# Merging two down groups by column, and turning x by way of HBM instead of on TensorE

### Which function is being tuned?

```python
def conv_ffn(h, w_up, conv_w, conv_b, w_down):
    s = h.shape[1]
    up = h @ w_up                                   # 2048 -> 2 x 5632
    padded = jnp.pad(up, ((0, 0), (CONV_WIDTH - 1, 0), (0, 0)))
    conv = conv_b
    for j in range(CONV_WIDTH):
        conv = conv + padded[:, j:j + s] * conv_w[j]
    gate, val = conv[..., :D_FF], conv[..., D_FF:]
    return (jax.nn.silu(gate) * val) @ w_down       # 5632 -> 2048

def reference(x, ...):
    for i in range(DEPTH):                          # DEPTH = 2
        h = rms_norm(x, norm_mix_g[i])
        if i % 2 == 0:
            ...                                     # gated and pooled mixer
        else:
            p = h @ w_in_odd[o]
            q = p[..., :C_WIDTH].reshape(bsz, s, C_HEADS, C_HEAD_DIM)
            k = p[..., C_WIDTH:2 * C_WIDTH].reshape(bsz, s, C_HEADS, C_HEAD_DIM)
            v = p[..., 2 * C_WIDTH:3 * C_WIDTH].reshape(bsz, s, C_HEADS, C_HEAD_DIM)
            f_logit = (p[..., 3 * C_WIDTH:] + b_forget[o]).astype(jnp.float32)
            log_f = jax.nn.log_sigmoid(f_logit)
            att = forgetting_attention(q, k, v, log_f).reshape(bsz, s, C_WIDTH)
            mix = att @ w_out_odd[o]
        x = x + mix
        x = x + conv_ffn(rms_norm(x, norm_ffn_g[i]), w_up[i], conv_w[i], conv_b[i], w_down[i])
    return rms_norm(x, final_norm_g)
```

### What does the change do?

In layer 0 the last two down groups are merged by column: the eight pieces run in the order `LAST0` (group, column), and the two pieces of a column add up in the same PSUM bank, so x gets one addition per column instead of two. TensorE no longer turns x for the odd mixer. Instead each finished column of x is stored to a scratch tensor in HBM (`store_column`), fetched back with its 32x32 blocks already in place (`fetch_blocks`, runs of 32 floats), and VectorE turns within the blocks in one step per chunk (`turn_within_blocks`). All four chunks take this way; the last two are turned and split at the third and fourth step of the odd mixer (steps count the pieces, from 0).

```diff
 def build(nc, x_in, norm_mix_g, norm_ffn_g, final_norm_g, w_in_even, ln_v_g, ln_v_b, w_spatial,
           b_spatial, w_pool, pool_scale, w_out_even, w_in_odd, b_forget, w_out_odd, w_up, conv_w,
-          conv_b, w_down, out, c_dram):
+          conv_b, w_down, out, c_dram, x_dram):
     D = x_in.shape[2]
...
     N_OUT1 = N_MIX1 + 48
     N_END = N_FFN[1] + 12 * NG
+    LAST0 = [(0, 0), (0, 1), (0, 2), (1, 0), (1, 1), (1, 2), (0, 3), (1, 3)]
     OUT0_ORDER = [(c, q) for c in range(4) for q in (2, 3, 0, 1)]
...
     Q_MIX1 = 12 + 4 * NG
-    A_OUT0, A_FFN, A_OUT1 = 0, [4, 4 + 4 * NG + 4], 4 + 4 * NG
+    A_OUT0, A_FFN, A_OUT1 = 0, [4, 4 + 4 * (NG - 1) + 4], 4 + 4 * (NG - 1)
...
     GAIN = [0, 2 * KC, KC, 3 * KC]
-    X_READY = [0, A_OUT0, A_FFN[0] + 4 * (NG - 1), A_OUT1, A_FFN[1] + 4 * (NG - 1)]
+    X_READY = [0, A_OUT0, A_FFN[0] + 4 * (NG - 2), A_OUT1, A_FFN[1] + 4 * (NG - 1)]
     Q_READY = [0, Q_FFN[0], Q_MIX1, Q_FFN[1], Q_FFN[1] + 4 * NG]
...
     X_IN = x_in[0].rearrange("(t p) d -> p t d", p=P)
     OUT = out[0].rearrange("(t p) d -> p t d", p=P)
+    X_COLUMNS = x_dram.rearrange("n a t i c -> n i a t c")
+    X_BLOCKS = x_dram.rearrange("n a t i (k j b) -> n j a (t i k) b", k=4, j=4)
...
         final_g = work[:, 0:2048]
         xT = [work[:, c0:c0 + 1024].rearrange("p (k t) -> p k t", k=4) for c0 in (0, 1024, 2048, 4096)]
+        blocks = [work[:, c0:c0 + 1024] for c0 in (0, 1024)]
         scaled = raw[:, 0:2, :]
...
         s_wp = sem("pool_product_done")
         s_turn = sem("x_turned")
+        s_column = [sem(f"x_column_stored{i}") for i in range(2)]
+        s_blocks = [sem(f"x_blocks_landed{i}") for i in range(2)]
         s_turn_hi = sem("turned_high")
...
-            if s in (1, 3) or (s, n) in ((0, 3), (2, 3)):
+            if s == 2:
+                return xT[2 + n % 2][:, kk, :]
+            if s in (1, 3) or (s, n) == (0, 3):
                 return xT[n if s else 0][:, kk, :]
...
                 panels(B + 116, NG - 1, 0)
                 panels(B + 120, NG - 1, 1)
-                down(B + 124, NG - 2)
-                down(B + 128, NG - 1)
+                if l == 0:
+                    for n, (second, q) in enumerate(LAST0):
+                        row = 4 * (NG - 2 + second)
+                        load(B + 124 + n, W_DOWN[l][:, row:row + 4, 512 * q:512 * q + 512])
+                else:
+                    down(B + 124, NG - 2)
+                    down(B + 128, NG - 1)
...
                             load(first + 4 + 4 * pair + 2 * j + k, W_IN1[:, 8 * k:8 * k + 8, bass.ds(col, 256)], r)
+            def store_column(n):
+
+                sp.wait_ge(s_xadd, X_READY[2] + n + 1)
+                for i in range(4):
+                    sp.dma_start(X_COLUMNS[n, i], x[32 * i:32 * i + 32, :, 512 * n:512 * n + 512])\
+                        .then_inc(s_column[n % 2], 16)
+
+            def fetch_blocks(n):
+
+                sp.wait_ge(s_column[n % 2], 64 * (n // 2 + 1))
+                if n >= 2:
+                    sp.wait_ge(s_turn, 4 * 2 + n - 1)
+                for j in range(4):
+                    sp.dma_start(blocks[n % 2][32 * j:32 * j + 32, :].rearrange("p (m b) -> p m b", b=32),
+                                 X_BLOCKS[n, j]).then_inc(s_blocks[n % 2], 16)
+
             for n, (j, k) in enumerate(MIX1_FIRST):
                 load(N_MIX1 + n, quad(W_IN1, k, 8) if j == "v" else half(W_IN1, k, 256 * (j // 2) + D * (j % 2)))
+                if n == 2:
+                    store_column(0)
+                if n == 3:
+                    store_column(1)
+                    fetch_blocks(0)
+                if n == 4:
+                    store_column(2)
+                    fetch_blocks(1)
+                if n == 5:
+                    fetch_blocks(2)
+                if n == 6:
+                    store_column(3)
+                    fetch_blocks(3)
             with sp.Fori(2, 5) as r:
...
                 c, g = B + 116, NG - 1
                 for k in range(16):
-                    if k >= 14 and l == 0:
-                        turned_high(s + 1, k - 14)
+                    if k == 15 and l == 0:
+                        turned_high(2, 0)
                     high(c + k + LEAD)
...
                     if l == 1 and k == 12:
                         link(a.activation(vsd, vvar, ACT.Sqrt))
-                    if l == 0 and k >= 13:
-                        squares(s + 1, k - 13)
+                    if l == 0 and 12 <= k < 15:
+                        squares(2, k - 12)
...
                     hh = 4 * first
                     if first == 0 and k == 0:
-                        turned_high(2, 2)
+                        turned_high(2, 1)
                         squares(2, 3)
                     if first == 0 and k == 1:
                         root(2)
-                    if first == 0 and k == 2:
-                        turned_high(2, 3)
+                    if first == 0 and k in (2, 3):
+                        turned_high(2, k)
                     if first == 0 and k == 5:
...
                 if 3 in tokens:
                     ins.then_inc(s_turn, 1)
+
+            def turn_within_blocks(n):
+
+                ve.wait_ge(s_blocks[n % 2], 64 * (n // 2 + 1))
+                ve.transpose(xT[2 + n % 2].rearrange("p k (g a) -> p k g a", a=32),
+                             blocks[n % 2].rearrange("p (g k b) -> p k g b", g=8, k=4)).then_inc(s_turn, 1)
...
                 c, g = B + 116, NG - 1
                 for k in range(16):
-                    if k >= 14 and l == 0:
-                        turned_low(s + 1, k - 14)
+                    if k == 15 and l == 0:
+                        turn_within_blocks(0)
+                        turned_low(2, 0)
                     low(c + k + LEAD)
+                    if k == 15 and l == 0:
+                        turn_within_blocks(1)
+                        add_to_x(X_READY[2] + 3, 3, c + k)
+                        turned_low(2, 1)
                     if k == 0:
...
                     if k < 8 and k % 2:
                         take_up(l, k // 2, g)
-                    if k >= 8 and not (l == 1 and k >= 12):
+                    if l == 0 and k in (11, 12, 13):
+                        add_to_x(X_READY[2] + k - 11, k - 11, c + k, sums=psT if k == 13 else None)
+                    if l == 1 and 8 <= k < 12:
                         add_to_x(A_FFN[l] + 4 * (NG - 2) + k - 8, k % 4, c + k)
...
                 for k in range(12):
                     if first == 0 and k == 0:
-                        turned_low(2, 2)
-                        turn_blocks(2, 3, (0, 1))
                         mean_square(2)
-                        turn_blocks(2, 3, (2, 3))
                     if first == 0 and k == 1:
                         rstd_columns(2)
-                    if first == 0 and k == 2:
-                        turned_low(2, 3)
+                    if first == 0 and k in (2, 3):
+                        turn_within_blocks(k)
+                        turned_low(2, k)
                     if first and k in (0, 2, 4):
...
                 turned_panel(c, j, H, r)
-            def down(l, g, c, r=0, frm=0, transposes=False):
-
-                if frm:
-                    pe.wait_ge(s_actlo, 22 * l + 2 * g + 2)
-                else:
-                    pe.wait_ge(s_actlo, at(22 * l + 2 * g + 2, 2, r))
+            def down(l, g, c, r=0):
+
+                pe.wait_ge(s_actlo, at(22 * l + 2 * g + 2, 2, r))
                 for n in range(4):
                     i = A_FFN[l] + 4 * g + n
                     pe.wait_ge(s_xadd, at(i - 1, 4, r))
-                    straight_quad(c + n, n % 2, Y, 4 * frm, True, True, r)
-                    if transposes and n >= 1:
-                        transpose_x(2, n - 1)
+                    straight_quad(c + n, n % 2, Y, 0, True, True, r)
+
+            def last_two_down0(c):
+
+                pe.wait_ge(s_actlo, 2 * NG - 2)
+                for n, (second, q) in enumerate(LAST0):
+                    if n == 0:
+                        pe.wait_ge(s_xadd, X_READY[2] - 1)
+                    if n == 1:
+                        pe.wait_ge(s_xadd, X_READY[2])
+                    if n == 2:
+                        pe.wait_ge(s_added, Q_FFN[0] + 4 * NG - 1)
+                    if n == 3:
+                        pe.wait_ge(s_actlo, 2 * NG)
+                    if n == 6:
+                        pe.wait_ge(s_xadd, X_READY[2] + 2)
+                    straight_quad(c + n, (0, 1, 0, 1)[q], Y, 4 * second, second == 0, second == 1,
+                                  ps=psT if q == 2 else psA)
...
                 for j in range(4):
                     panel(l, NG - 1, j, B + 116 + 2 * j)
-                down(l, NG - 2, B + 124)
                 if l == 0:
-                    down(l, NG - 1, B + 128, frm=1, transposes=True)
+                    last_two_down0(B + 124)
                 else:
+                    down(l, NG - 2, B + 124)
```

(7 more changed lines are left out.)

### What does the profiler show before the change?

One profiled execution on the slowest core, in us unless ns is written; L12 is line 12 of the kernel. 1 busy time (PEld: TensorE's weight loads), 2 busy tenths in 40 slices (PEclk: granted clock), 3 DMA queues, 4 the chain that ended last, 5 costly groups with the idle time before them and its releaser, 6 DMA issues.

```text
span 2085.3 us, 29751 instructions
## 1 busy us (share of the span) xinstructions
PE 2074.9 (100%) x10928; PEld 1792.0 (86%) x10928; DVE 1594.7 (76%) x2053; ACT 1054.2 (51%) x1102; POOL 26.2 (1%) x57
## 2 busy tenths in 40 slices
PE   9999999999999999999999999999999999999998
PEld 8888888888888888888888888888888888888887
DVE  7988886777677776778788788997776677767676
ACT  7654564445444544456454554465454445444454
POOL 0000000000000000000000000000000000000000
PEclk9999999999999999999999999999999999999999
DMA  8656565655555655655565565556555556556553
GB/s 281 221 168 207 179 210 185 194 195 185 190 191 182 207 184 181 200 187 166 186 215 156 189 209 181 170 186 215 194 185 187 195 183 206 181 181 201 182 191 112
DMA packets 317476, 397.17 MB, mean 190 GB/s; under 512 B 8644, under 2 KB 241132, under 8 KB 317292
## 3 DMA queue, kind: packets, MB, share of 16 engines
q1 hardware_dynamic: 313788, 391.40, 56.9%
q0 software_dynamic: 1056, 3.16, 0.7%
q10 hardware_dynamic: 2576, 1.85, 0.3%
HBM read 394.28 MB, written 2.11 MB: 190 GB/s over the span
## 4 chain that ended last, share of the span: by engine, by line
PE 99%; DVE 1%; ACT 0%; issue 0%; POOL 0%; DVEq 0%; ACTq 0%; POOLq 0%
PE ps_turned L1392 37%; PE ps_straight L1431 35%; PE ps_turned L1401 20%; PE ps_straight L1392 1%; PE ps_turned L1431 1%; PE ps_straight L1401 1%; PE ps_straight L1671 0%; PE ps_straight L1681 0%; PE ps_turned L1461 0%; DVE w_low L855 0%; PE ps_straight L1483 0%; PE ps_straight L1569 0%; PE ps_straight L1691 0%; PE ps_straight L1615 0%; PE ps_straight L1614 0%
## 5 line engine op out<-in xcount | busy, mean ns | idle before, releaser
L855 DVE TENSOR_TENSOR w_low<-w_raw,w_high 128x2048 fp32r<-128x2048 f32 x369 | 844.6, 2292 | 329.7 <-ACT w_high L455 297.3
L455 ACT ACTIVATE w_high<-w_raw 128x2048 fp32r<-128x2048 f32 x368 | 704.4, 1918 | 660.8 <-PE ps_straight L1431 282.4
L1392 PE MATMUL ps_turned<-h_split,w_high 128*128 128x512 f32 x3456 | 802.9, 390 | 0.0
L1392 PEld LDWEIGHTS ps_turned<-h_split,w_high 128*128 128x128 f32 x3456 | 643.6, 188 | 130.5
L1401 PEld LDWEIGHTS ps_turned<-h_split,w_low 128*128 128x128 f32 x3456 | 425.4, 192 | 6.2 <-DVE w_low L855 0.3
L1401 PE MATMUL ps_turned<-h_split,w_low 128*128 128x256 f32 x3456 | 429.2, 283 | 0.0
L1431 PE MATMUL ps_straight<-w_high,y_split 128*128 128x512 f32 x1792 | 425.5, 390 | 0.1
L1431 PEld LDWEIGHTS ps_straight<-w_high,y_split 128*128 128x128 f32 x1792 | 335.9, 188 | 70.0 <-issue 0.5
L1431 PE MATMUL ps_straight<-w_low,y_split 128*128 128x512 f32 x896 | 221.3, 389 | 0.0
L1431 PEld LDWEIGHTS ps_straight<-w_low,y_split 128*128 128x128 f32 x896 | 168.2, 188 | 34.9
L1102 DVE SCALAR_TENSOR_TENSOR work<-work,conv_columns 128x256 f32<-128x256 f32 x352 | 154.6, 481 | 11.0
(11 more groups left out here) (204 smaller groups left out, 760.0 us busy)
## 6 DMA issues: line engine op xcount, KB each, us to landing
w_raw<-in_w_up SPq DMA_DIRECT2D x176, 1024.0 KB, 5.0
w_raw<-in_w_down SPq DMA_DIRECT2D x88, 1024.0 KB, 5.0
w_raw<-in_w_in_odd SPq DMA_DIRECT2D x48, 1024.0 KB, 5.5
w_raw<-in_w_in_even SPq DMA_DIRECT2D x23, 1024.0 KB, 5.8
w_raw<-in_w_out_even SPq DMA_DIRECT2D x16, 1024.0 KB, 5.0
w_raw<-in_w_out_odd SPq DMA_DIRECT2D x16, 1024.0 KB, 5.3
work<-c_rows POOLq DMA_DIRECT2D x8, 256.0 KB, 6.5
x<-in_x SPq DMA_DIRECT2D x3, 512.0 KB, 12.1
```

Source lines behind the costliest of these rows:

```text
L455: a.activation(wh[:, s, :], raw[:, s, :], ACT.Copy).then_inc(s_high, 1)
L855: ve.tensor_tensor(wl[:, s, :], raw[:, s, :], wh[:, s, :].bitcast(F32), ALU.subtract).then_inc(s_low, 1)
L1392: ins = pe.matmul(ps[:, 2 * slot + m, :], hi[:, kk, P * m:P * m + P], acts[:, K, :], start=(K == 0 and not narrow_ran), stop=(K == KC - 1) ...
```

### How fast was the old version?

| | before |
|---|---|
| time, median of 3 runs | 2087.96 us (2087.54 to 2088.69) |
| time of the profiled execution | 2087.01 us |
| its span | 2085.3 us |
| granted TensorE clock | 0.999 |
| TensorE busy | 2074.9 us, 100% of the span |
| VectorE busy | 1594.7 us, 76% |
| ScalarE busy | 1054.2 us, 51% |
| DMA | 397.17 MB, mean 190 GB/s |
| chain that ended last | PE 99%, DVE 1% |

### What was expected?

The prediction took TensorE, busy without a gap where the change acts, to bound the kernel: -3.1 us of transposes plus 7.5 us of waiting gave +4.4 us, so 2092.4 us, range 2087.0 to 2098.0.

### Faster or slower?

Change in run time: +0.41%.

The changed kernel takes 2096.01 us (2095.4 to 2097.0) against 2087.85 us of before, so 8.2 us slower: 1.0041 times, 95% interval 1.0031 to 1.0051 (the two medians alone give 1.0039). The profiled execution took 2095.4 us, its span 2093.7 us (before 2085.3), the mean granted clock 0.997.

What follows compares the result with a forecast made beforehand.

Steps and rivals of the forecast that it cites:

- TensorE work that goes: On TensorE where the change acts: the 24 transposes of x go, taking 3.1 us off the time.
- the end of the spreading: On VectorE, ahead of the last chunk's turn: the spreading of rstd ends near 994.4 us instead of 995.9.
- the last halves: ScalarE's and VectorE's halves of the last chunk, about 2.7 us after its 1.2 us turn, end near 998.4 us.
- TensorE's arrival: TensorE comes to the forget sums at 990.9 us, which is 994.0 less 3.1.
- the wait at some 7.5 us: Ahead of the forget sums, TensorE waits some 7.5 us for the last chunk of h.
- a fetch of 4096 packets: In the trip of x through HBM: one fetch moves in some 3 us, at about 11 ns a packet.
- The prediction's sum: Whole kernel: 3.1 us saved and 7.5 us waited make it 4.4 us slower; slower was given 0.54.
- The way to the other side: VectorE, relieved of some 7 us, readies the last chunk in time; full 3.1 us kept, 2084.9 us; faster given 0.06.

### Why it came out so: right in the mechanism, too small in the sum

The main cause of the 8.2 us is that VectorE turns the last chunk of x behind a weight split (the subtraction that makes a weight piece's low part, 2.29 us) and the spreading of rstd (sixteen small turns that lay the norm's factors out along the rows, 3.97 us), so that TensorE stands idle for 7.24 us ahead of the forget sums. Moving the last turn and its halves ahead of both brought the time from 2096.01 to 2088.39 us, and the wait to 0.6 us; leaving out the last chunk's store and fetch altogether left the wait at 7.2 us and the time at 2096.67 us.

- The prediction said that time is won only by TensorE work that goes, 3.1 us for the 24 transposes: right in kind, and a little too large. The odd mixer's first matmul started 2.5 us earlier. The transposes' busy time overlaps their neighbours': before, eight transposes showed 1.04 us busy from 958.45 us, and the next piece started at 959.24, 0.79 us after them.
- It put the end of the spreading near 994.4 us, the last halves near 998.4, TensorE's arrival at 990.9, and so the wait at some 7.5 us. The spreading ended at 996.35, the last halves at 1000.75 and the forget sums began at 1000.90, but TensorE came late too, at 993.66, and the wait was 7.24 us. The order on VectorE was the right mechanism; that the size of the term was so near is luck, because both sides slipped by about as much. The late second chunk of the next point, which the prediction did not have, held back both: when it was fetched earlier (with the last turn already moved), the last halves were ready at 992.18 instead of 994.30 us and TensorE came at 991.88 instead of 993.82.
- Missed: a second wait. The prediction priced a fetch of 4096 packets at some 3 us, from 11 ns for each of another queue's packets, and took no wait from the transfers. The weights were indeed never late, but the second chunk was: 8.0 us passed from its fetch's first issue to its landing (and the packets that the trip adds took about 20 ns each, an estimate); its turn waited 1.30 us and TensorE 1.82 us at the second piece. The cause was not the moving of bytes alone but the queue of issues on SP, where a column's store took 2.5 to 2.8 us to issue and the fetches of the first three chunks 4.1 to 5.9 us. With the last turn already moved, fetching that chunk ahead of the third column's store cut this wait from 1.7 to 0.2 us, and the time from 2088.39 to 2085.9 us.
- Missed: the clock. After the idle time the granted clock was 0.50 (1.2 GHz), and the stretch from the forget sums to the next piece grew from 3.68 to 5.14 us, 1.5 us more. A wait of 2.9 us (with the spreading alone moved behind the last turn) still cost it: the forget sums took 5.22 us there, and 3.87 us where the wait was 0.6 us.
- The prediction's sum, -3.1 + 7.5 = +4.4 us, fell short at the terms left out, the second wait and the clock, not at the one that it rested on: -2.5 + 7.2 + 1.8 + 1.5 = +8.0, and 0.35 us more of TensorE between the waits (9.4 us longer, 9.06 of it waits) make the 8.4 us by which the spans differ.
- The way to the other side that the prediction named, VectorE running ahead by the 7 us that it was relieved of, did not come: VectorE came to the weight split at 990.17 us, and before at 989.64. Its waits grew instead: between 900 and 1020 us it waited 14.3 us for ScalarE's high parts (before 5.6 us) and 2.0 us for fetched blocks. That the saved work went into these waits is read from them; no run tested it.

With both orders mended (the last turn ahead of the split, the second fetch ahead of the third store) the kernel took 2085.9 us against 2087.49 of before, 0.9994 times with an interval of 0.9984 to 1.0003: the 2.5 us that the change takes from TensorE are there in the trace, less two waits of 0.2 and 0.5 us, and the piece behind the forget sums starts at 996.02 instead of 997.69 us; but the interval does not tell the time from before's.

### What carries over to other kernels?

Where an engine is busy without a gap, work taken from it is worth its own length and no more; what decides is whether each of its inputs is still ready when it now arrives, so follow the producing engine's program order up to each such input, not its total load. Work moved onto another engine's queue takes the place that the program gives it: put it ahead of whatever is not yet needed (here a spreading that VectorE first reads three pieces later). Add to a long wait of TensorE (here those of 2.9 and 7.2 us, not that of 1.8 us) what its matmuls lose at the lower clock behind it.

### What did the hardware show that was not expected?

- Issuing is not free on SP: four stores of 128 KB took 2.5 to 2.8 us, four fetches of 128 KB in runs of 128 bytes took 2.75 to 5.9 us, where three weight loads of 1 MB beside them took 0.66 to 0.85 us each. Why some fetches took twice as long to issue as others is not shown. The Trainium skill, "DMA: Bandwidth & Descriptors", "Why small descriptors are slow (HBM only)", names a fixed cost for each packet; here the fetches and stores together took about 20 ns a packet (the estimate above), and no run separates a fixed part. What TensorE met was the place in the line of issues: with the second chunk's fetch issued 3 us earlier its wait fell from 1.7 to 0.2 us.
- The granted clock fell to the lower level around a wait of only 2.9 us (means of 0.92 over the wait and 0.63 over the 4 us behind it, in which it went between 2.4 and 1.2 GHz), while the 1.8 us wait at the second piece left it at 1.00.
- One VectorE turn of 128x1024 took 1.24 us, the sixteen turns of 32x256 that turned one chunk before 7.0 us; the single turn needs its blocks put in place by the trip through HBM.
